# State-space sums issued two heads ahead, and the delta-net inverse started in packed 32x32 blocks

## The diff under test

State-space: PE issues sums(0) and sums(1) ahead of the first step, and sums(r+2) behind the y product of r; at a group's start the last quarter of a tile moves behind sums(0). ACT empties slot 3 first and takes the exponentials two heads ahead behind it.

Delta-net: levels 0 to 4 work on the diagonal 32x32 blocks alone. These are gathered into a packed form of five chunks by 32 columns, the four blocks of a chunk on the four quarters of the partitions. A product is then 20 matmuls of 32x32x32, each on the partitions of its block. The masks of levels 0 to 3 are applied in one instruction a direction, that of level 4 behind level 0. The last subtraction of level 4 writes the blocks into the full xt and xi, which POOL has cleared; levels 5 and 6 go on as before. Slots in the table turn by one. The next head's projection starts one quarter ahead of a head's sums, its third tile stands in levels 3 to 6 and not 2 to 5, and its fourth behind the inverse. `taps` of the third tile moves into the scan; aqk and qg are multiplied within levels 0 and 1.

The core of the diff:

```diff
@@ state-space, PE
-                    if n % 2:
+                    if n % 2 and n < 7:
                         project(tile(i, 1), n // 2)
                 sums(i, 0)
+                project(tile(i, 1), 3)
+                sums(i, 1)
                 for r in range(SR):
-                    if r + 1 < SR:
-                        sums(i, r + 1)
                     project(tile(i, 2 + r), 0)
                     project(tile(i, 2 + r), 1)
...
                     last.then_inc(m_used, 1)
+                    if r + 2 < SR:
+                        sums(i, r + 2)
                     project(tile(i, 2 + r), 2)
                     project(tile(i, 2 + r), 3)
@@ state-space, ACT
                 exponentials(i, 0)
+                exponentials(i, 1)
                 for r in range(SR):
-                    if r + 1 < SR:
-                        exponentials(i, r + 1)
                     n = r + 2
                     if n < SXT:
                         gate(i, n)
                     elif i + 1 < SG:
-                        if n > SXT:
-                            silu(i + 1, n - SXT - 1)
                         first_tap(i + 1, n - SXT, tile(i, n))
+                    if r + 2 < SR:
+                        exponentials(i, r + 2)
                     high(tile(i, n + NW))
-                if i + 1 < SG:
-                    silu(i + 1, SCONV - 1)
+                    if n >= SXT and i + 1 < SG:
+                        silu(i + 1, n - SXT)
@@ delta-net, PE
+                def small_product(key, a, b):
+                    s = use(key)
+                    for c in range(NC):
+                        at = slice(c * BLOCK, (c + 1) * BLOCK)
+                        for r in range(NB):
+                            moving = eye32[rows(r)] if b is None else b[rows(r), at]
+                            last = nc.tensor.matmul(ps[rows(r), s, at], a[rows(r), at], moving, start=True, stop=True)
+                    done(key, last)
...
+                for n in range(SMALL):
                     for dr in range(2):
-                        pe.wait_ge(level_ready[dr], LEVELS * i + n + 1)
+                        pe.wait_ge(level_ready[dr], 4 * i + (2 if n == SMALL - 1 else 1))
                         if n:
                             pe.wait_ge(x_ready[dr], LEVELS * i + n)
+                            small_product(("lx", i, n, dr), small_level(n, dr), xt32[:, dr])
+                        else:
+                            small_product(("xt", i, n, dr), small_level(n, dr), None)
+                    if n >= 3:
+                        project(j, 2, n - 3)
+                    if n:
+                        for dr in range(2):
+                            pe.wait_ge(lx_ready[dr], NX * i + n)
+                            small_product(("xt", i, n, dr), xi32[:, dr], lx32[:, dr])
+                            small_product(("xi", i, n, dr), lx32[:, dr], xi32[:, dr])
+                for n in range(SMALL, LEVELS):
+                    for dr in range(2):
...
+                        product(("lx", i, n, dr), level[:, dr], xt[:, dr])
+                        if dr == 0:
+                            project(j, 2, n - 3)
...
+                project(j, 3, 0)
                 project(j, 3, 1)
@@ delta-net, POOL
+            def zeros(i):
+                if i:
+                    pool.wait_ge(osq, GVT * i)
+                nc.gpsimd.memset(xt[:], 0.0)
+                nc.gpsimd.memset(xi[:], 0.0).then_inc(zeroed, 1)
@@ delta-net, DVE
+                    blocks = level[:, dr, 0:W]
+                    for r in range(NB):
+                        nc.vector.tensor_copy(cut(blocks)[rows(r)], block_of(ba[:, dr], r))
...
+                            for r in range(NB):
+                                last = nc.vector.tensor_tensor(block_of(xt[:, dr], r), cut(xt32[:, dr])[rows(r)],
+                                                               cut(src[:, 0:W])[rows(r)], ALU.subtract)
...
+                    if n == 2:
+                        for dr in range(2):
+                            next_level(SMALL, dr)
+                    if n == 3:
+                        taps(j, 1)
...
+                    if m == 0:
+                        taps(j, 2)
```

More of the change, by code:

```diff
@@ L55 @@
 LEVELS = 7
+BLOCK, SMALL = 32, 5
+NB = P // BLOCK
 PH, NK, TOPK, PHALF = 8, 128, 16, 128
@@ L88, in level_masks, with small_level_masks @@
     r, c = np.arange(P)[:, None], np.arange(P)[None, :]
-    low = [(r // s % 2 == 1) & (c // s == r // s - 1) for s in (1 << n for n in range(LEVELS))]
+    low = [(r // s % 2 == 1) & (c // s == r // s - 1) for s in (1 << n for n in range(SMALL, LEVELS))]
     return np.stack([np.stack(low, 1), np.stack([m.T for m in low], 1)], 1).astype(np.float32)
+def small_level_masks():
+    r, c = np.arange(P)[:, None] % BLOCK, np.arange(BLOCK)[None, :]
+    low = [(r // s % 2 == 1) & (c // s == r // s - 1) for s in (1 << n for n in range(SMALL))]
+    high = [(c // s % 2 == 1) & (r // s == c // s - 1) for s in (1 << n for n in range(SMALL))]
+    return np.stack(low + high + [r == c], 1).astype(np.float32)
 class Slots:
@@ L1221, in _ @@
         def _(sp):
-            sp.dma_start(convw[:], d["gdn_conv"]).then_inc(small, 16)
-            sp.dma_start(masks[:], d["levels"]).then_inc(small, 16)
+            sp.dma_start(convw[:], d["gdn_conv"]).then_inc(consts_loaded, 16)
+            sp.dma_start(masks[:], d["levels"]).then_inc(consts_loaded, 16)
+            sp.dma_start(masks32[:], d["levels32"]).then_inc(consts_loaded, 16)
             def weights(g):
@@ L1355, in _, with product @@
+                def product(key, a, b):
+                    s = use(key)
+                    for c in range(NC):
+                        last = nc.tensor.matmul(ps[:, s, cs(c)], a[:, cs(c)], b[:, cs(c)], start=True, stop=True)
+                    done(key, last)
+                for n in range(SMALL):
                     for dr in range(2):
-                        pe.wait_ge(level_ready[dr], LEVELS * i + n + 1)
+                        pe.wait_ge(level_ready[dr], 4 * i + (2 if n == SMALL - 1 else 1))
@@ L1357, in _ @@
                         if n:
                             pe.wait_ge(x_ready[dr], LEVELS * i + n)
[L1359 to L1365, removed]
@@ L1566, in _ @@
                                         ).then_inc(w_low, 1)
+                if g % GTILES == 1 and g > 1:
+                    zeros(g // GTILES - 1)
+            zeros(GH - 1)
         @block.vector
@@ new lines, in _ @@
+                        dve.drain()
+                        dve.sem_inc(x_ready[dr], 1)
+                    if n == 0:
+                        src, free = result(("qk", i))
+                        nc.vector.tensor_tensor(aqk[:], aqk[:], bcast(src[:, 0:T], 1, [P, 2, T]), ALU.mult
+                                                ).then_inc(free, 1)
+                        for dr in range(2):
+                            nc.vector.tensor_tensor(cut(level32[:, dr]), cut(level[:, dr, 0:W]),
+                                                    bcast(masks32[:, (dr + 1) * SMALL - 1], 1, [P, NC, BLOCK]), ALU.mult)
+                        dve.drain()
+                        for dr in range(2):
+                            dve.sem_inc(level_ready[dr], 1)
+                        taps(j, 0)
@@ new lines, in _ @@
+                    if n == 1:
+                        nc.vector.tensor_tensor(qg[:], qg[:], bcast(q, 1, [P, 2, T]), ALU.mult)
+                        dve.drain()
+                        dve.sem_inc(aqk_ready, 1)
+                        if i:
+                            invert_out(i - 1)
+                    if n == 2:
+                        for dr in range(2):
+                            next_level(SMALL, dr)
+                    if n == 3:
+                        taps(j, 1)
+                for n in range(SMALL, LEVELS):
+                    for dr in range(2):
+                        src, free = result(("xt", i, n, dr))
+                        nc.vector.tensor_tensor(xt[:, dr], xt[:, dr], src[:, 0:T], ALU.subtract).then_inc(free, 1)
+                        if n < LEVELS - 1:
+                            src, free = result(("xi", i, n, dr))
+                            nc.vector.tensor_tensor(xi[:, dr], xi[:, dr], src[:, 0:T], ALU.subtract
```

124 lines of the change are left out of this document (66 added, 58 removed).

## The computation

```python
acs = cumsum(dt * a)
lmat = exp(where(tril, acs[i] - acs[j], -inf))
y_in = einsum((C @ B.T) * lmat, x * dt)          # within a chunk
y_x  = einsum(C, state) * exp(acs)               # from the state
```

```python
m = where(strict, (k * beta) @ k.T * decay, 0)
tmat = inverse(m + eye)                          # unit lower triangular
u = tmat @ (v * beta)
w = tmat @ (k * beta * exp(gc))
v_new = u - w @ s
o = (q * exp(gc)) @ s + (where(incl, q @ k.T * decay, 0)) @ v_new
s = s * exp(gc[-1]) + (k * exp(gc[-1] - gc)).T @ v_new
```

## Baseline

| | us |
|---|---|
| median of 3 runs (5780.11 to 5799.26) | 5791.54 |
| the profiled execution | 5781.69 |
| its span | 5779.6 |
| PE busy | 4648.6 (80%) |
| DVE busy | 4033.4 (70%) |
| ACT busy | 1786.4 (31%) |
| POOL busy | 1078.0 (19%) |

### Its profile

The page is one execution under the profiler, slowest core; times in us unless marked ns, Lnnn a source line. Parts: engine busy times, 40 slices in busy tenths (PEclk is TensorE's granted clock), DMA queues, the critical chain, the costliest instruction groups (busy, mean ns, idle before and its releaser), DMA issues. The chain is left out here.

```text
span 5779.6 us, 79343 instructions
## 1 busy us (share of the span) xinstructions
PE 4648.6 (80%) x28690; PEld 4283.1 (74%) x28690; DVE 4033.4 (70%) x7722; ACT 1786.4 (31%) x2400; POOL 1078.0 (19%) x636
## 2 busy tenths in 40 slices
PE   4577776856469999999588888887864579999998
PEld 3577775755369989998578888886864478899996
DVE  0355555359869999999355555555378869999997
ACT  0233332212443333333222222221221633333333
POOL 0111110011014333332100000000011023333332
PEclk8688988977679999999799999998976789999999
DMA  9111100211289999998100000000110399999996
GB/s 386 47 37 37 37 34 8 77 33 33 87 315 405 391 384 404 408 401 342 56 26 26 26 26 26 26 19 21 60 41 25 145 359 398 387 401 405 405 402 251
DMA packets 287577, 1068.94 MB, mean 185 GB/s; under 512 B 24241, under 2 KB 130993, under 8 KB 214321
## 3 DMA queue, kind: packets, MB, share of 16 engines
q0 software_dynamic: 73728, 536.90, 22.9%
q1 hardware_dynamic: 176816, 395.50, 18.7%
q10 hardware_dynamic: 36864, 134.23, 5.9%
HBM read 1004.16 MB, written 62.39 MB: 185 GB/s over the span
## 5 line engine op out<-in xcount | busy, mean ns | idle before, releaser
L2205 POOL DMA_INDIRECT dense_ring<-in_peer_uv,rows x512 | 774.2, 1512 | 1822.1 <-DVE dense_total L2335 1225.5
L2219 PE MATMUL psum<-peer_in_hi,dense_u_hi 128*128 128x384 f32 x2048 | 691.9, 338 | 65.3 <-DVE dense_u_lo L2317 65.2
L2219 PE MATMUL psum<-peer_in_hi,dense_u_lo 128*128 128x384 f32 x2048 | 691.0, 337 | 0.0
L2219 PE MATMUL psum<-peer_in_lo,dense_u_hi 128*128 128x384 f32 x2048 | 689.7, 337 | 0.0
L2335 DVE SCALAR_TENSOR_TENSOR dense_total<-dense_ring,dense_scaled,dense_total 128x1024 f32<-128x1024 f32 x508 | 629.0, 1279 | 0.1
L2322 DVE SCALAR_TENSOR_TENSOR dense_ring<-dense_ring,tokens 128x1024 f32<-128x1024 f32 x512 | 623.5, 1218 | 0.0
L2230 PE MATMUL psum<-dense_v_hi,dense_a_hi 128*128 128x512 f32 x1536 | 598.4, 390 | 10.4 <-DVE dense_a_lo L2351 10.2
L2230 PE MATMUL psum<-dense_v_hi,dense_a_lo 128*128 128x512 f32 x1536 | 602.5, 392 | 0.0
L2230 PE MATMUL psum<-dense_v_lo,dense_a_hi 128*128 128x512 f32 x1536 | 601.9, 392 | 0.0
L2219 PEld LDWEIGHTS psum<-peer_in_hi,dense_u_hi 128*128 128x128 f32 x2048 | 387.7, 189 | 77.4 <-DVE dense_u_lo L2317 67.8
L2317 DVE TENSOR_TENSOR dense_u_lo<-dense_u,dense_u_hi 128x1024 fp32r<-128x1024 f32 x256 | 313.6, 1225 | 156.4 <-ACT dense_u_hi L2271 151.8
(11 more groups left out here) (373 smaller groups left out, 9974.3 us busy)
## 6 DMA issues: line engine op xcount, KB each, us to landing
dense_u<-in_peer_u SPq DMA_DIRECT2D x256, 512.0 KB, 9.5
dense_v<-in_peer_uv ACTq DMA_DIRECT2D x256, 512.0 KB, 8.9
mod_w<-in_w_mod SPq DMA_DIRECT2D x24, 2048.0 KB, 16.4
gate_matrix<-gate_stage SPq DMA_DIRECT2D x12, 4096.0 KB, 11.2
dense_g<-gate_matrix SPq DMA_DIRECT2D x128, 384.0 KB, 12.6
gdn_w<-in_gdn_w_in SPq DMA_DIRECT2D x48, 512.0 KB, 3.5
ssd_w<-in_ssd_w_in SPq DMA_DIRECT2D x40, 512.0 KB, 3.5
top_w<-in_peer_w_q SPq DMA_DIRECT2D x32, 512.0 KB, 3.9
```

The lines of the kernel that those rows point to most:

```text
L2205: nc.gpsimd.indirect_dma_start(out=ring[:, s % RING], out_offset=None, in_=uv_dram, in_offset=bass.IndirectOffsetOnAxis(ap=rows[:, s // NG ...
L2219: last = nc.tensor.matmul(out, w[:, b, cut], parts[x][:, kt], start=(kt == 0 and m == 0), stop=(kt == KT - 1 and m == 2))
```

## A guess before measuring

Both edited stages were taken as bound by waits between PE and DVE, not throughput. State-space 102 plus delta-net 174 less 8 gave 268 us off 5781.69: 5514, stated as 5525; own range 5450 to 5590, wider 5440 to 5650.

## Timing with the edit

Faster: a run takes 3.0% less time than it did.

The changed kernel takes 5614.22 us (median of 3 runs, 5598.83 to 5617.21) against 5791.54: ratio 0.970, interval 0.968 to 0.972. The forecast was 5525 and its range 5440 to 5650, so the time lies inside, 89 us above the point. The profiled execution has a span of 5612.4 us.

| stage, from the first row of one to the last of the other | before | after | difference | forecast |
|---|---|---|---|---|
| state-space: first step-size projection (L589; after L599) to last y product | 801.2 | 708.7 | -92.5 | -102 |
| delta-net: first step-size projection (L1073; after L1084) to the last product of the output's norm (L1283; after L1313) | 1240.0 | 1154.8 | -85.2 | -166 |
| everything else, not edited | 3738.4 | 3748.9 | +10.5 | 0 |

What follows compares the result with a forecast made beforehand.

Steps and rivals of the forecast that it cites:

- the rival with the low clock: Both edited stages: clock stays low, y product 5.74 us, levels 5 and 6 slow (3 us a head); 5612 us, chance 14%.
- State-space step, 14.3 us: State-space groups: PE's loop with slot stall sets the step at 14.3 us; seven steps 100 instead of 129.6 us.
- Group starts, 6 us of gain: State-space group starts: sums(0) ahead of the last quarter tile, 1.8 us earlier on DVE's path; some 6 us in four groups.
- Price of a small product, 0.5 us: Delta-net inverse, levels 0 to 4: a product of 40 small records takes 0.5 us on PE, near the close starts.
- Small levels, 26.8 us: Delta-net levels 0 to 4: 26.8 us a head against 48.6, by the chain of waits; DVE-bound at level 1.
- Rival "31 ns a record": Delta-net small tiles keep 31 ns a record, 1.2 us a product, levels 39 us; 5625 us; small tiles weak 16% in all.
- The other price that I weighed, 1.0 us a product: Delta-net small products at a floor of about 25 ns from start to start; some 5585 us, half of the 16%.
- Clock: Delta-net: low level expected through levels 0 to 4, quarter tiles 1.5 us more on average; levels 5 and 6 may start slow.
- Head boundary, 5 us of gain: Delta-net: the quarter tile now ahead of a head's sums fills an idle 0.9 us at the boundary; 5 us in all.
- POOL's clears, 8 us of loss: Delta-net: POOL's two clears of 1280 columns may slow a DVE instruction beside them; 1 us a head, 8 in all.
- Behind the inverse, put at nothing: Delta-net: a quarter tile moved behind the inverse costs nothing; `taps(2)` behind the vn copies is hidden, otherwise 2.1 us a head.
- the rival "slower": Delta-net: small tiles run one behind another at 118 ns a record, 132 us a head; about 6350 us, chance 3%.

Runs made afterwards that it cites:

- kk early, all products on PE: Changed kernel with the kk and qk products right behind a head's five transposes, all 26 small products left on TensorE: 5538.81 us.

## Review

### Why the prediction was right and where it was not

- **The time as a whole:** 5614 lies in the range of 5440 to 5650, which takes in the next two rivals, and outside the forecast's own 5450 to 5590. Nearest by its time is the rival with the low clock (5612), and that by luck: its y products of 5.74 us and its slower levels 5 and 6 did not come (2.98 us; 19.7 against 21.0 before).
- **State-space step, 14.3 us:** right, 14.36, with y product, stall and sums each as worked out. Seven steps of the first group went from 129.6 to 98.5 us, 31.1 instead of the 29.5 forecast. With the other groups the steps give 9 us more than forecast; the group starts take 18 away. So the 92.5 us measured come near the 102 in part because two errors offset each other.
- **Group starts, 6 us of gain:** wrong in sign; from one group's last y product to the next's first 3 to 4 us are lost. I looked at the 1.8 us by which DVE gets the sums earlier, and costed ACT's order at nothing. But ACT empties the slot of the moved tile before the exponentials, and these are on the path. The second head's sums wait for them too (PE stands 3.96 us ahead of 339.30 in the first group), and on DVE their differences stand ahead of the first `m`.
- **Price of a small product, 0.5 us:** right: 0.55 at 2.4 GHz and 0.76 at 1.2. So were ACT on 160 columns (0.29 us) and the block copies (0.31); DVE took 0.32 where I had 0.37.
- **Small levels, 26.8 us:** this is the term that failed, 33.8 measured. Each product is as fast as I said, but I summed the chain of waits only and never asked how fast PE gets instructions. The change makes 1040 records of 260. DVE did not bind at levels 1 and 4 as I had named; its longest share, 22.6 us over the heads, is at level 0. Against the forecast it is 7.7 us in each of seven heads and 10.7 in the last, 65 of the 81 us missing.
- **Rival "31 ns a record":** the size was right, the reason wrong. I had it as the array's pace; the array takes 80 records in 1.48 us even at 1.2 GHz (3799.76 above). It is the supply that sets 27 to 30 ns. Its small levels came to 39 us and its time to 5625. The other price that I weighed, 1.0 us a product, gives 26 x 1.0 + 8 = 34 us in the same sum, which is the measured length, but not by that mechanism: no product took 1.0 us without a stop in it.
- **Clock:** right for levels 0 to 4: granted 0.69 in head 3 (below), the low level for 22 us of a head. It does not explain the missing 7 us: the small levels take 33.3 us with 14.1 of them at the low level (kk early, all products on PE), 33.8 with 22.2 (after) and 33.0 with 30.7 (after, last head). The next row is the stretch of head 3's small levels, columns as in the earlier trace rows.

```profile
3240.74:3274.00 33.26, 21.36 (x1066) 19.02 (x1065) 20.21 (x48) 8.89 (x16) 2.35 (x1) 0.69 0.06 20
```

- **Head boundary, 5 us of gain:** wrong: the first part of a head is 1.7 us longer than before. I counted the idle 0.9 us that the quarter tile fills, not the wait for ACT that it had covered where it came from, nor the clock behind that wait. With the forecast 5 this makes 17 of the 81 us.
- **POOL's clears, 8 us of loss:** they take 1.16 us each, and DVE's instructions beside them keep their 0.34 us; I find no cost.
- **Behind the inverse, put at nothing (the quarter tile, `taps(2)` "hidden"):** partly wrong. From the first `ks` product to the next head it is 2.0 us longer; levels 5 and 6 give 1.3 of it back. PE's waits there grew from 3.4 to 4.4 us a head. Most of that is for DVE's state, ahead of which `taps(2)` now stands (below, before and after, over the whole stage). No run moved `taps(2)` back, so this cause is argued and not shown. With it, and with POOL's 8 us that were not lost, the terms make about 79 of the 81 us.

```profile
PE psum L1276 <- DVE gdn_state L1723: 1.6, 7, 0.2
```

```profile
PE psum L1306 <- DVE gdn_state L1824: 6.7, 7, 1.0
```

- **Additivity and the rival "slower":** the parts add up, and no trace shows tiles in series.

### What to carry to other kernels

Where a change multiplies the instructions of one engine, price their supply beside their run time: instructions of a stretch by the time that a block of them takes to come, here 256 in 3.6 to 4.0 us for PE. Work that stands there where PE waits for another engine costs little: here two quarter tiles more left the small levels at 33.3 us, against 33.8. A piece of work that is moved leaves two gaps to look at, the wait that it covered and the queue (here ACT's) in which its result is picked up.

### What the runs showed of the hardware that I had not expected

- PE's supply: 128 weight loads and 128 matmuls of 32x32 run in about 1.9 us and are followed by a stop of 1.6 to 2.0, which ends 1.2 to 1.6 us after a packet of 16 KB has landed on the instruction queue. With each matmul doubled, 8 x 1040 more records and as many weight loads brought the instruction queue from 161 to 226 packets of 16 KB over the whole run, 65 more, or 256 instructions a packet. The Trainium skill ("Runtime: NRT & Kernel Launch", Instruction fetch mechanics) has the same 16 KiB and 256 instructions and says that crossing a block is mostly hidden. The traces agree on the block and not on the hiding.
- Small matmuls in different places of the array overlap closely: 80 of them in 1.48 us at 1.2 GHz, 18 ns each with the last one's own time. The floor of about 25 ns that the prediction weighed (the Trainium skill, "TensorE: Matmul & The Clock Gate", "Wait — 56ns, not 53.3ns?") does not hold between tiles that differ.
- DVE transposes 32x32 blocks over 160 columns in 0.345 us, nearly as short as the subtraction that it replaces (0.32). The Trainium skill ("VectorE: DVE Perf Modes", Rules for kernel authors) names DVE as the fastest place for 32x32. The runs agree: the changed kernel transposes the same blocks at level 0 by a product with the identity, 0.55 us on PE (3240.74 above), with a subtraction on DVE behind it. A DMA was not tried.
